# Stick-breaking scores taken over x: the key weights multiplied into the queries, four heads at a time

## Chip, cores and metric

One Trainium2 chip, the same program on 8 cores, each of which makes 64 of the 512 output rows. The metric is the device time in microseconds of the slowest core. The cores don't talk to each other; each streams all weights for itself.

## What is computed

One layer of a decoder: x of 512 x 1024 is normalised, projected, and goes through four mixers (mLSTM `a`, short convolution `b`, a state-space scan `c`, stick-breaking attention `d`) whose outputs are lifted, gated, summed and projected; then a gated feed-forward network with a convolution. The change touches mixer `d` alone:

```python
xn = rmsnorm(x, mix_norm_g[l]);  p = xn @ w_in[l]          # sq, sk, sv are columns of p, 4 heads of 128 each
z = einsum('bhtd,bhsd->bhts', qblk, kh)                    # qblk is scaled by 128 ** -0.5
mask = key_pos[None, :] < t_pos[:, None]
log_rest = where(mask, log_sigmoid(-z), 0.0)
R = cumsum(shifted by one key, over the keys, reverse=True)
A = where(mask, exp(log_sigmoid(z) + R), 0.0)
out = einsum('bhts,bhsd->bhtd', A, vh)
```

## The kernel before

Each core has the 512 rows of x up to its last one as keys, and 66 rows of its own (64 and 2 in front for the convolution) as queries. All large weights come from HBM through one stream of 170 units of 512 KB, 128 partitions x 1024 floats, issued by SP in the order of `ORDER`. Most units are **split**: ACT copies the unit to a rounded part `w_hi` (`hi_until`, L904 to 913), DVE subtracts it from the unit to get `w_lo` (`lo_until`, L1229 to 1236), and PE makes three fast multiplies (high x high, high x low, low x high) in place of one slow fp32 multiply. There are five places for such parts (`PARTS`). Units in `WHOLE` are used as they are, as plain fp32, where one multiply is two instructions.

**Buffers of the stream.** A unit lands in one of five buffers `raw`, in `raw_more` (eight, in the room of the normalised `xn_hi` and `xn_lo`, so only once those are done with), `raw_early`, `raw_spare` or `raw_late`. `ring_slots` (L164) picks each unit's buffer on the host. SP waits, in order, until the unit that had the buffer before is free: a split unit at its `w_lo`, a whole one when PE has used it (L482 to 498). `lead(u)` (L232) says how many units may be split by the time that u is used: at most five beyond it, and none whose buffer hangs on a later unit.

**The mixer** runs in 15 slots. In slot s PE takes batch s (four units, 24 split multiplies of 512 columns for the core's own rows: L550; a batch is a `row` batch for one mixer or a `gate` batch), then the small work of the mixers that is due, then `window(s + 1)`: 24 split multiplies of 512 columns that project all 512 keys to 128 features (L577). Windows 0 to 7 feed mixers `c` and `a`. Windows 8 to 11 are the keys of the four heads of `d`, `dk`. Slots 9 to 12 make one head's scores each (`d_score`, L748 to 758), ACT its softplus (L1094 to 1100), DVE the addition and the mask (L1488 to 1493), and the next slot PE its suffix sums over the keys into the same PSUM bank (L738 to 747), DVE the minimum (L1486) and ACT the exponential (L1093). In slots 11 and 12 PE sums x weighted with mixer `a`'s weights (`weighted_x`, `az`), which ACT's `z_put` takes out of PSUM; in slot 13 come the values of `a`, and after slot 14 `weighted_x` for `d` (`dz`), the lifts, the output projection and the feed-forward network.

Each engine does its instructions in the order in which the program lists them; the order by hand is the same loop over slots on PE (L626), ACT (L991) and DVE (L1310). PSUM has eight banks; `bank_plan` lists who has each one after whom, and `take` waits until the one before is read.

Of the kernel before, what the change touches and what calls it, by code (L numbers as in the profile page):

```python
# [53 lines left out]
X0, B0, AK0, DK0 = 0, 4, 6, 8  # L54
WINDOWS, SLOTS = 12, 15
# [77 lines left out]
WHOLE = [u for u in ORDER if u[0] in ("lift", "out") and u[-1] % 2 or u[0] == "up" and u[-1] == 3 or u[0] == "down" and u[1] >= NFF - 2 or u[0] == "value"]  # L133
# [21 lines left out]
LAST_WINDOW, LAST_BATCH = UNIT[("win", WINDOWS - 1)], UNIT[batch_units(BATCHES - 1)[-1]]  # L155
# [42 lines left out]
def bank_plan():  # L198
# [8 lines left out]
    plan["M2"] += ["g_u", "spread_rest0", "c_turn2", "a_score2", "d_score0", "d_score2", "a_sum"]  # L207
    plan["M3"] += ["n0", "n1", "g_rows", "spread_rest1", "c_turn3", "a_score3", "d_score1", "d_score3"]
# [35 lines left out]
def build(nc, w_stream, w_small, x_win, x_keys, x_own, x_tok, vecs, rows, final, consts, out_tok):  # L244
# [95 lines left out]
    dk = nc.alloc_sbuf_tensor_at("dk", [P, D_HEADS, T], F32, offset=FEAT)  # L340
# [3 lines left out]
    d_sp = nc.alloc_sbuf_tensor_at("d_sp", [P, D_HEADS, SC], F32, offset=WIN + 4 * 4 * T)  # L344
    d_w = nc.alloc_sbuf_tensor_at("d_w", [P, D_HEADS, SC], F32, offset=WIN + 4 * 4 * T + 4 * 4 * SC)
# [62 lines left out]
    def tiles_of(bank, n, width):  # L408
# [8 lines left out]
        a_exp a_scores a_z a_den_sum a_recip a_sq a_sum a_rstd ya_made d_scores d_log d_soft d_suffix d_exp d_w_made  # L417
# [47 lines left out]
    def _(sp):  # L465
# [6 lines left out]
        for n, u in enumerate(ORDER):  # L472
# [34 lines left out]
    def _(pool):  # L507
        pool.dma_start(ws_raw[:], w_small).then_inc(S["ws_loaded"], 16)
        pool.dma_start(row[:], rows).then_inc(S["row_loaded"], 16)
        pool.wait_ge(*read("d_score3"))  # L510
# [8 lines left out]
    def _(pe):  # L519
# [72 lines left out]
        def weighted_x(k, x, weights):  # L592


            ps = take(f"{x}z{k}")
            for j in range(NB):
                ins = pe.matmul(ps[:, 0:SC], keys[:, j, k * P:k * P + P], weights[:, :, j * OWN:j * OWN + OWN],
# [28 lines left out]
        for s in range(SLOTS):  # L626
# [158 lines left out]
        pe.wait_ge(S["d_w_made"], D_HEADS)  # L785
# [93 lines left out]
    def _(act):  # L879
# [111 lines left out]
        for s in range(SLOTS):  # L991
# [97 lines left out]
            if 10 <= s < 10 + D_HEADS:  # L1089
                q = s - 10  # L1090
                act.wait_ge(*read(f"d_score{q}"))
                table(EXP_LN)
                act.activation(d_w[:, q, :], d_w[:, q, :], ACT.Exp).then_inc(S["d_exp"], 1)  # L1093
            if 9 <= s < 9 + D_HEADS:  # L1094
                q = s - 9
                table(EXP_LN)
                act.wait_ge(S["d_scores"], q + 1)
                link(act.activation(d_w[:, q, :], ps_of(f"d_score{q}")[:, 0:SC], ACT.Abs))
                link(act.activation(d_w[:, q, :], d_w[:, q, :], ACT.Exp, scale=-1.0))
                act.activation(d_w[:, q, :], d_w[:, q, :], ACT.Ln, bias=one).then_inc(S["d_log"], 1)  # L1100
# [117 lines left out]
    def _(dve):  # L1218
# [91 lines left out]
        for s in range(SLOTS):  # L1310
# [7 lines left out]
            elif AK0 <= s < DK0:  # L1318
# [164 lines left out]
            if 10 <= s < 10 + D_HEADS:  # L1483
                q = s - 10
                dve.wait_ge(S["d_suffix"], q + 1)
                dve.tensor_scalar(d_w[:, q, :], ps_of(f"d_score{q}")[:, 0:SC], 0.0, None, op0=ALU.min)\  # L1486
                    .then_inc(freed(f"d_score{q}"), 1)
            if 9 <= s < 9 + D_HEADS:  # L1488
                q = s - 9
                dve.wait_ge(S["d_log"], q + 1)  # L1490
                link(dve.scalar_tensor_tensor(out=d_sp[:, q, :], in0=ps_of(f"d_score{q}")[:, 0:SC], scalar=0.0,
                                              in1=d_w[:, q, :], op0=ALU.max, op1=ALU.add))
                dve.tensor_tensor(d_sp[:, q, LAST], d_sp[:, q, LAST], strict, ALU.mult).then_inc(S["d_soft"], 1)
# [152 lines left out]
def lay_out(inputs):  # L1646
# [10 lines left out]
    windows = np.concatenate([cx[:, 0:768], ak, sk], axis=1)  # L1657
# [96 lines left out]
```

## Time and profile before

| | |
|---|---|
| median of 3 runs | 389.72 us (389.55 to 391.02) |
| the profiled execution | 388.85 us |
| its span on the slowest core, first to last instruction | 387.1 us (cores 383.0 to 387.1) |
| PE busy | 361.7 us, 93% |
| DVE busy, ACT busy | 263.9 us, 246.8 us |
| read from HBM | 94.86 MB, 246 GB/s over the span |
| granted TensorE clock, mean of the slowest core | 0.976 |

Times inside the execution are counted from the first instruction of the slowest core. A row of a timeline has the start, the length, the engine, the line, what is written from what, the shape and the count. Multiplies are pipelined: their recorded lengths overlap, and the distance between starts is what each takes of the engine.

The chain that ended last goes through the last units of the stream: DMA of `raw_more` from 347.9 us for 19.7 us, then PE's last multiplies, the last sums and the norm.

### The profile page before, as it was taken

To read this page: it belongs to the slowest core of one execution; us is meant where nothing else is said; L and a number is where in the kernel's file an instruction comes from. 1 tells how busy PE (TensorE), PEld (TensorE's weight loads), DVE (VectorE), ACT (ScalarE), POOL (GpSimd) and SP (SyncE) were. 2 spreads that over 40 slices of the span, in tenths; PEclk is the share of its full clock that TensorE was granted. 3 is DMA by queue.
4 is the path that set the end of the run, shared out by engine and by line. 5 is a ranking of instruction groups with operands and counts; after the bars stand their busy time and mean duration, and the time that the engine had idled before them with its cause. 6 is when DMAs were issued, how large, how long until landed. Compare 5 with 4: busy or idle time off the path is not lost. (4 is left out here: it accounts for less than half of the span.)

```text
span 387.1 us, 4772 instructions; the slowest of 8 cores (383.0 to 387.1 us)
## 1 busy us (share of the span) xinstructions
PE 361.7 (93%) x1707; PEld 242.9 (63%) x1707; DVE 263.9 (68%) x422; ACT 246.8 (64%) x369; POOL 3.0 (1%) x9
## 2 busy tenths in 40 slices
PE   0998699999999999989999999999999999999883
PEld 0765467776677678767787786844445465655460
DVE  2854898799597855487265421468457999999864
ACT  3867857877985535545676564132359998998752
POOL 1000000000000000000000000000010000000000
PEclk9999699999999999999999999999999999999969
DMA  7999579776369577168992996999889999999801
GB/s 226 326 337 340 179 196 276 235 221 216 107 193 289 175 213 220 55 203 287 317 323 67 286 328 225 306 325 336 276 250 292 314 325 335 346 329 315 265 10 27
DMA packets 26567, 95.70 MB, mean 247 GB/s; under 512 B 3022, under 2 KB 3166, under 8 KB 26544
## 3 DMA queue, kind: packets, MB, share of 16 engines
q1 hardware_dynamic: 26080, 94.39, 76.9%
q0 software_dynamic: 320, 0.87, 0.8%
q8 instruction: 14, 0.23, 0.2%
q10 hardware_dynamic: 144, 0.14, 0.1%
q14 instruction: 9, 0.07, 0.1%
HBM read 94.86 MB, written 0.26 MB: 246 GB/s over the span
## 5 line engine op out<-in xcount | busy, mean ns | idle before, releaser
L1234 DVE TENSOR_TENSOR w_lo<-raw,w_hi 128x1024 fp32r<-128x1024 f32 x83 | 99.1, 1220 | 31.7 <-ACT w_hi L912 31.5
L912 ACT ACTIVATE w_hi<-raw 128x1024 fp32r<-128x1024 f32 x83 | 85.9, 1053 | 25.4 <-PE ps_P L577 10.0
L577 PE MATMUL ps_P<-xn_hi,w_hi 128*128 128x512 f32 x96 | 40.9, 426 | 12.3 <-DVE xn_lo L1262 9.8
L550 PE MATMUL ps_O<-w_hi,xo_hi 128*66 128x512 f32 (+1 forms) x120 | 47.6, 396 | 0.0
L550 PE MATMUL ps_O<-w_lo,xo_hi 128*66 128x512 f32 (+1 forms) x120 | 47.2, 393 | 0.0
L550 PE MATMUL ps_O<-w_hi,xo_lo 128*66 128x512 f32 (+1 forms) x120 | 47.1, 392 | 0.0
L577 PE MATMUL ps_P<-xn_hi,w_lo 128*128 128x512 f32 x96 | 39.3, 409 | 0.0
L577 PE MATMUL ps_P<-xn_lo,w_hi 128*128 128x512 f32 x96 | 39.3, 409 | 0.0
L577 PEld LDWEIGHTS ps_P<-xn_hi,w_hi 128*128 128x128 f32 x96 | 19.3, 201 | 18.3 <-issue 11.2
L550 PE MATMUL ps_P<-w_hi,x_hi 128*66 128x512 f32 x66 | 27.7, 420 | 0.4 <-issue 0.3
L1234 DVE TENSOR_TENSOR w_lo<-raw_more,w_hi 128x1024 fp32r<-128x1024 f32 x20 | 24.1, 1216 | 5.5 <-ACT w_hi L912 5.4
L550 PE MATMUL ps_P<-w_lo,x_hi 128*66 128x512 f32 x66 | 26.0, 394 | 0.0
L550 PE MATMUL ps_P<-w_hi,x_lo 128*66 128x512 f32 x66 | 25.9, 393 | 0.0
L886 ACT ACT_TABLE_LOAD x17 | 21.8, 1283 | 2.9 <-DVE d_w L1486 1.4
L550 PEld LDWEIGHTS ps_O<-w_lo,xo_hi 128*66 128x66 f32 (+1 forms) x120 | 16.4, 137 | 11.2
L550 PEld LDWEIGHTS ps_O<-w_hi,xo_hi 128*66 128x66 f32 (+1 forms) x120 | 16.4, 137 | 10.6 <-DVE w_lo L1234 0.4
L550 PEld LDWEIGHTS ps_O<-w_hi,xo_lo 128*66 128x66 f32 (+1 forms) x120 | 16.4, 137 | 10.6
L912 ACT ACTIVATE w_hi<-raw_more 128x1024 fp32r<-128x1024 f32 x20 | 20.7, 1052 | 2.3 <-PE ps_O L550 1.3
L577 PEld LDWEIGHTS ps_P<-xn_lo,w_hi 128*128 128x128 f32 x96 | 19.2, 200 | 4.4
L577 PEld LDWEIGHTS ps_P<-xn_hi,w_lo 128*128 128x128 f32 x96 | 19.3, 201 | 3.8
L1239 DVE SCALAR_TENSOR_TENSOR f_cv<-ps_O,vec,f_cv 128x64 f32<-128x64 f32 x88 | 18.8, 276 | 2.3 <-ACT f_cv L1174 1.9
L863 PE MATMUL ps_M<-down_hi,h_parts 128*128 128x512 f32 x36 | 19.0, 529 | 0.0
(284 smaller groups left out, 597.4 us busy)
## 6 DMA issues: line engine op xcount, KB each, us to landing
raw<-w_stream SPq DMA_DIRECT2D x93, 512.0 KB, 6.3
raw_more<-w_stream SPq DMA_DIRECT2D x50, 512.0 KB, 10.1
raw_late<-w_stream SPq DMA_DIRECT2D x19, 512.0 KB, 8.7
xw<-x_win SPq DMA_DIRECT2D x4, 512.0 KB, 8.6
raw_early<-w_stream SPq DMA_DIRECT2D x4, 512.0 KB, 18.1
keys<-x_keys SPq DMA_DIRECT2D x4, 512.0 KB, 19.7
raw_spare<-w_stream SPq DMA_DIRECT2D x4, 512.0 KB, 10.6
cst<-consts SPq DMA_DIRECT2D x1, 497.5 KB, 15.6
```

What stands on the lines that cost most here:

```text
L550: ins = pe.matmul(ps[0:x.shape[-1], :], x[:, k0 + k, :], w[:, c], start=(first and k == 0 and q == 0), stop=(last and k == 1 and q == 2))
L577: ins = pe.matmul(ps[:, :], w[:, c], x[:, k, :], start=(k == 0 and q == 0), stop=(k == KD - 1 and q == 2))
L863: ins = pe.matmul(ps[:, :], h_parts[:, f, :], w[:, e * T:e * T + T], start=(f == 0 and q == 0), stop=False, skip_group_check=True)
L886: act.preload_act_table_set(name)
L912: act.activation(parts_of(u)[0], place, ACT.Copy).then_inc(S["hi_made"], 1)
L1234: dve.tensor_tensor(parts_of(u)[1], raw_of(u)[0], parts_of(u)[0].bitcast(F32), ALU.subtract)\
L1239: return dve.scalar_tensor_tensor(out=out, in0=x, scalar=w, in1=out, op0=ALU.mult, op1=ALU.add)
```

## The change

The scores of head h are q_h K_h^T with K_h = xn W_h. After the change the 128 columns of W_h come in transposed, as one whole unit `qk` a head, and PE multiplies the head's 66 queries by them: 1024 features x 66 queries, eight plain fp32 multiplies a head, in slot 8 (`D_QUERY`). ACT and DVE split the result into `qp_hi` and `qp_lo`. In slot 9 (`D_SCORE`) the scores of all four heads, 264 columns, are taken over x itself: for each of four blocks of 128 keys, eight feature blocks x three split multiplies with `xn_hi` or `xn_lo` as weights. ACT scales them by the keys' norm on the way out of PSUM, and makes the softplus of all heads and keys in three passes over 1056 elements. In slot 10 (`D_SUM`) the suffix sums are made a key block at a time for all heads. Key windows 8 to 11 are gone, and with them four split units; the four `qk` units stand behind batch 8 in the stream. `raw_more` opens when the scores are made.

```diff
-X0, B0, AK0, DK0 = 0, 4, 6, 8
-WINDOWS, SLOTS = 12, 15
+X0, B0, AK0 = 0, 4, 6
+WINDOWS, SLOTS = 8, 15
+D_QUERY, D_SCORE, D_SUM = 8, 9, 10
...
 def slot_units(s):
-    return batch_units(s) + ([("win", s + 1)] if s + 1 < WINDOWS else []) + ([("value", n) for n in range(4)] if s == 13 else [])
+    return batch_units(s) + ([("win", s + 1)] if s + 1 < WINDOWS else []) + ([("value", n) for n in range(4)] if s == 13 else []) + ([("qk", h) for h in range(D_HEADS)] if s == D_QUERY else [])
...
-WHOLE = [u for u in ORDER if ... or u[0] == "value"]
+WHOLE = [u for u in ORDER if ... or u[0] in ("value", "qk")]
...
-LAST_WINDOW, LAST_BATCH = UNIT[("win", WINDOWS - 1)], UNIT[batch_units(BATCHES - 1)[-1]]
+PAST_SCORES, LAST_BATCH = UNIT[batch_units(D_SUM)[0]], UNIT[batch_units(BATCHES - 1)[-1]]
...
-    last.update({RING + r: (LAST_WINDOW, 0) for r in range(EXTRA)})
+    last.update({RING + r: (PAST_SCORES, 0) for r in range(EXTRA)})
...
-    plan["M2"] += [..., "a_score2", "d_score0", "d_score2", "a_sum"]
-    plan["M3"] += [..., "a_score3", "d_score1", "d_score3"]
+    plan["M2"] += [..., "a_score2", "d_score2", "d_sum2", "a_sum"]
+    plan["M3"] += [..., "a_score3", "d_score3", "d_sum3"]
+    for e in range(2):
+        plan[f"P{e}"] += [f"qk{2 * h + e}" for h in range(D_HEADS)] + [f"d_score{e}", f"d_sum{e}"]
...
-    dk = nc.alloc_sbuf_tensor_at("dk", [P, D_HEADS, T], F32, offset=FEAT)
+    qp_hi = nc.alloc_sbuf_tensor_at("qp_hi", [P, KD, SC], F32R, offset=FEAT)
+    qp_lo = nc.alloc_sbuf_tensor_at("qp_lo", [P, KD, SC], F32R, offset=FEAT + 4 * KD * SC)
+    d_s = nc.alloc_sbuf_tensor_at("d_s", [P, NB, SC], F32, offset=WIN)
...
 # SP, gate of the raw_more buffers
-                sp.wait_ge(S["split_used"], USED[ORDER[LAST_WINDOW]])
+                sp.wait_ge(S["d_scores"], NB)
...
 # PE
-            if 10 <= s < 10 + D_HEADS:
-                q = s - 10
-                ps = ps_of(f"d_score{q}")
-                pe.wait_ge(S["d_soft"], q + 1)
-                pe.matmul(ps[:, 0:SC], neg_tri, d_sp[:, q, :], start=False, stop=False, skip_group_check=True)
-                for j in range(1, NB):
-                    ins = pe.matmul(ps[:, 0:SC - j * OWN], neg_ones, d_sp[:, q, j * OWN:SC], start=False, ...)
-                ins.then_inc(S["d_suffix"], 1)
-            if 9 <= s < 9 + D_HEADS:
-                q = s - 9
-                ps = take(f"d_score{q}")
+            if s == D_QUERY:
                 pe.wait_ge(*read(f"turned{B_DQ}"))
-                pe.wait_ge(*read(f"win{DK0 + q}"))
+                for i in range(D_HEADS):
+                    w = arrived(("qk", i))
+                    for e in range(2):
+                        ps = take(f"qk{2 * i + e}")
+                        for k in range(4):
+                            ins = pe.matmul(ps[:, k * OWN:k * OWN + OWN], w[:, (4 * e + k) * P:(4 * e + k) * P + P], dq[:, i, :],
+                                            start=True, stop=True)
+                        if e == 0:
+                            ins.then_inc(S["qk"], 1)
+                    ins.then_inc(S["split_used"], 1)
+            if s == D_SCORE:
+                pe.wait_ge(*read(f"qk{2 * D_HEADS - 2}"))
+                pe.wait_ge(*read(f"qk{2 * D_HEADS - 1}"))
                 for j in range(NB):
-                    ins = pe.matmul(ps[:, j * OWN:j * OWN + OWN], dk[:, q, j * P:j * P + P], dq[:, q, :], ...)
-                ins.then_inc(S["d_scores"], 1)
+                    ps = take(f"d_score{j}")
+                    c = slice(j * P, j * P + P)
+                    for k in range(KD):
+                        for q, (x, w) in enumerate(((xn_hi, qp_hi), (xn_hi, qp_lo), (xn_lo, qp_hi))):
+                            ins = pe.matmul(ps[:, 0:SC], x[:, k, c], w[:, k, :], start=(k == 0 and q == 0),
+                                            stop=(k == KD - 1 and q == 2))
+                    ins.then_inc(S["d_scores"], 1)
+            if s == D_SUM:
+                pe.wait_ge(S["d_soft"], 1)
+                for j in reversed(range(NB)):
+                    ps = take(f"d_sum{j}")
+                    ins = pe.matmul(ps[:, 0:SC], neg_tri, d_sp[:, j, :], start=True, stop=(j == NB - 1))
+                    for i in range(j + 1, NB):
+                        ins = pe.matmul(ps[:, 0:SC], neg_ones, d_sp[:, i, :], start=False, stop=(i == NB - 1))
+                    ins.then_inc(S["d_suffix"], 1)
...
-        pe.wait_ge(S["d_w_made"], D_HEADS)
+        pe.wait_ge(S["d_w_made"], 1)
...
 # ACT, in place of Abs, Exp, Ln and Exp a head in slots 9 to 13
+            if s in (D_QUERY, D_SCORE, D_SUM):
+                hi_until(lead(batch_units(b)[3]))
+            if s == D_QUERY:
+                for n in range(2 * D_HEADS):
+                    i, e = n // 2, n % 2
+                    ...
+                    act.activation(qp_hi[:, 4 * e:4 * e + 4, i * OWN:i * OWN + OWN], tiles_of(PLACE[f"qk{n}"][0], 4, OWN),
+                                   ACT.Copy).then_inc(S["qk_hi"], 1)
+            if s == D_SCORE:
                 table(EXP_LN)
+                for j in range(NB):
+                    act.wait_ge(S["d_scores"], j + 1)
+                    act.activation(d_s[:, j, :], ps_of(f"d_score{j}")[:, 0:SC], ACT.Copy, scale=r_key[:, 1, j:j + 1])\
+                        .then_inc(freed(f"d_score{j}"), 1)
+                ...
+                link(act.activation(d_w[:], d_s[:], ACT.Abs))
+                link(act.activation(d_w[:], d_w[:], ACT.Exp, scale=-1.0))
+                act.activation(d_w[:], d_w[:], ACT.Ln, bias=one).then_inc(S["d_log"], 1)
+            if s == D_SUM:
                 table(EXP_LN)
+                act.wait_ge(S["d_arg"], 1)
+                act.activation(d_w[:], d_w[:], ACT.Exp).then_inc(S["d_exp"], 1)
...
 # DVE, in place of the steps a head in slots 9 to 13
-            elif DK0 <= s < WINDOWS:
-                window_scaled(s, dk[:, s - DK0, :])
...
+            if s in (D_QUERY, D_SCORE, D_SUM):
+                lo_until(lead(batch_units(s)[3]))
+            if s == D_QUERY:
+                for n in range(2 * D_HEADS):
+                    i, e = n // 2, n % 2
+                    dve.wait_ge(S["qk_hi"], n + 1)
+                    q = (slice(None), slice(4 * e, 4 * e + 4), slice(i * OWN, i * OWN + OWN))
+                    dve.tensor_tensor(qp_lo[q], tiles_of(PLACE[f"qk{n}"][0], 4, OWN), qp_hi[q].bitcast(F32), ALU.subtract)\
+                        .then_inc(freed(f"qk{n}"), 1)
+            if s == D_SCORE:
+                dve.wait_ge(S["d_log"], 1)
+                link(dve.scalar_tensor_tensor(out=d_sp[:], in0=d_s[:], scalar=0.0, in1=d_w[:], op0=ALU.max, op1=ALU.add))
+                dve.tensor_tensor(..., strict..., ALU.mult).then_inc(S["d_soft"], 1)
+            if s == D_SUM:
+                for n, j in enumerate(reversed(range(NB))):
+                    dve.wait_ge(S["d_suffix"], n + 1)
+                    dve.tensor_tensor(d_w[:, j, :], ps_of(f"d_sum{j}")[:, 0:SC], d_s[:, j, :], ALU.add)\
+                        .then_inc(freed(f"d_sum{j}"), 1)
+                ...
+                dve.tensor_scalar(d_w[:], d_w[:], 0.0, None, op0=ALU.min).then_inc(S["d_arg"], 1)
+            if s == D_SUM + 1:
+                dve.wait_ge(S["d_exp"], 1)
+                dve.tensor_tensor(..., strict..., ALU.mult).then_inc(S["d_w_made"], 1)
...
 # host
+        elif u[0] == "qk":
+            stream[n] = sk[:, P * u[1]:P * u[1] + P].T
```

## Rows read from the trace of the kernel before

**Rows 1.** Page: busy time and share; granted clock in 40 slices, in tenths.

```profile
PE 361.7 (93%) x1707; PEld 242.9 (63%) x1707; DVE 263.9 (68%) x422; ACT 246.8 (64%) x369; POOL 3.0 (1%) x9
...
PEclk9999699999999999999999999999999999999969
```

**Rows 2.** Who PE waited for from 100 to 282 us: total, times, longest.

```profile
PE ps_P L577 <- DVE w_lo L1234: 1.0, 1, 1.0
```

**Rows 3.** Timeline of PE: windows 7 to 11 and what lies around them.

```profile
123.54 0.50 PE L577 MATMUL ps_P<-xn_hi,w_hi 128*128 128x512 f32 x1
...
129.10 0.41 PE L634 MATMUL ps_O<-cst,rows_tok 66*128 66x66 f32 x4
...
136.02 0.50 PE L577 MATMUL ps_P<-xn_hi,w_hi 128*128 128x512 f32 x1
...
141.64 0.39 PE L550 MATMUL ps_O<-w_hi,xo_hi 128*70 128x512 f32 x1
...
149.91 1.11 PE L756 MATMUL ps_M<-dq,dk 128*128 128x66 f32 x8
150.83 0.48 PE L577 MATMUL ps_P<-xn_hi,w_hi 128*128 128x512 f32 x1
...
156.37 0.39 PE L550 MATMUL ps_O<-w_hi,xo_hi 128*66 128x512 f32 x1
...
161.90 0.41 PE L653 MATMUL ps_M<-cst,bcx_tok 70*128 70x70 f32 x4
...
163.04 0.66 PE L743 MATMUL ps_M<-d_sp,cst 128*128 128x264 f32 x2
...
164.27 1.06 PE L756 MATMUL ps_M<-dq,dk 128*128 128x66 f32 x8
166.30 0.47 PE L577 MATMUL ps_P<-xn_hi,w_hi 128*128 128x512 f32 x1 [0.97 <-DVE w_lo L1234]
```

**Rows 4.** Stretches: length, busy time by engine, granted clock, DMA share, GB/s.

```profile
94.48:101.64 7.16, 7.16 (x25) 5.70 (x25) 6.32 (x8) 6.96 (x10) 0.00 (x0) 0.76 0.72 221
...
266.00:290.00 24.00, 23.59 (x91) 10.98 (x90) 13.27 (x22) 10.10 (x25) 1.05 (x2) 1.00 0.88 273
290.00:350.00 60.00, 59.47 (x253) 34.30 (x252) 55.75 (x106) 54.54 (x94) 0.00 (x0) 1.00 0.99 324
```

**Rows 5.** ACT's groups, 80 to 240 us: busy us, mean ns, idle before.

```profile
L912 ACT ACTIVATE w_hi<-raw 128x1024 fp32r<-128x1024 f32 x48 | 49.7, 1054 | 15.8 <-PE ps_P L577 6.8 <-PE ps_O L550 5.0 <-DMA raw<-w_stream 3.8
...
L988 ACT ACTIVATE z<-ps_P,vec 128x264 f32<-128x264 f32 x16 | 7.6, 476 | 13.1 <-PE ps_P L597 13.1
...
L1098 ACT ACTIVATE d_w<-ps_M 128x264 f32<-128x264 f32 x4 | 1.5, 377 | 0.0
```

**Rows 6.** DVE's groups, 80 to 240 us.

```profile
L1234 DVE TENSOR_TENSOR w_lo<-raw,w_hi 128x1024 fp32r<-128x1024 f32 x46 | 55.0, 1221 | 23.1 <-ACT w_hi L912 23.0
...
L1463 DVE TENSOR_TENSOR ec<-ec,cbm 128x1056 f32<-128x1056 f32 x2 | 2.4, 1244 | 0.0
...
L1468 DVE TENSOR_TENSOR ea<-ea,ps_M 128x264 f32<-128x264 f32 x4 | 1.5, 422 | 0.1
```

**Rows 7.** Timeline of PE: plain fp32 multiplies of 66 and of 264 columns.

```profile
120.67 1.90 PE L714 MATMUL ps_M<-ct,bt 128*128 128x66 f32 x16
122.50 1.11 PE L588 MATMUL ps_M<-aq,ak 64*128 64x66 f32 x16
...
181.54 7.28 PE L597 MATMUL ps_P<-ea,keys 128*128 128x264 f32 x32
```

**Rows 8.** DMA issues at 132.2, and 133.2 to 138.3 us: median to landing.

```profile
raw<-w_stream SPq DMA_DIRECT2D x1, 512.0 KB, 3.2
...
raw<-w_stream SPq DMA_DIRECT2D x4, 512.0 KB, 6.0
```

**Rows 9.** Page: weight loads of 128 and of 66 columns; busy, mean ns, idle before.

```profile
L577 PEld LDWEIGHTS ps_P<-xn_hi,w_hi 128*128 128x128 f32 x96 | 19.3, 201 | 18.3 <-issue 11.2
...
L550 PEld LDWEIGHTS ps_O<-w_lo,xo_hi 128*66 128x66 f32 (+1 forms) x120 | 16.4, 137 | 11.2
```

More of the change, by code:

```diff
@@ L129 @@
 UNIT = {u: n for n, u in enumerate(ORDER)}
-WHOLE = [u for u in ORDER if u[0] in ("lift", "out") and u[-1] % 2 or u[0] == "up" and u[-1] == 3 or u[0] == "down" and u[1] >= NFF - 2 or u[0] == "value"]
+WHOLE = [u for u in ORDER if u[0] in ("lift", "out") and u[-1] % 2 or u[0] == "up" and u[-1] == 3 or u[0] == "down" and u[1] >= NFF - 2 or u[0] in ("value", "qk")]
 SPLITS = [u for u in ORDER if u not in WHOLE]
@@ L509, in _ @@
         pool.dma_start(row[:], rows).then_inc(S["row_loaded"], 16)
-        pool.wait_ge(*read("d_score3"))
+        pool.wait_ge(S["d_scores"], NB)
         pool.dma_start(x_own_tok[:], x_tok).then_inc(S["tok_loaded"], 16)
@@ L596, in weighted_x @@
             for j in range(NB):
-                ins = pe.matmul(ps[:, 0:SC], keys[:, j, k * P:k * P + P], weights[:, :, j * OWN:j * OWN + OWN],
+                ins = pe.matmul(ps[:, 0:SC], keys[:, j, k * P:k * P + P], weights[:, :, j * OWN:j * OWN + OWN] if x == "a" else weights[:, j, :],
                                 start=(j == 0), stop=(j == NB - 1))
@@ L1088, in _ @@
                 rstd(rs_c[:], "c_sum", OWN, 4 * P).then_inc(S["c_rstd"], 1)
-            if 10 <= s < 10 + D_HEADS:
-                q = s - 10
-                act.wait_ge(*read(f"d_score{q}"))
-                table(EXP_LN)
-                act.activation(d_w[:, q, :], d_w[:, q, :], ACT.Exp).then_inc(S["d_exp"], 1)
-            if 9 <= s < 9 + D_HEADS:
-                q = s - 9
+            if s in (D_QUERY, D_SCORE, D_SUM):
[3 more added lines that the diff above has]
+                    i, e = n // 2, n % 2
+                    if e == 0:
+                        act.wait_ge(S["qk"], i + 1)
+                    else:
+                        act.wait_ge(S["split_used"], USED[("qk", i)])
+                    act.activation(qp_hi[:, 4 * e:4 * e + 4, i * OWN:i * OWN + OWN], tiles_of(PLACE[f"qk{n}"][0], 4, OWN),
+                                   ACT.Copy).then_inc(S["qk_hi"], 1)
+            if s == D_SCORE:
+                table(EXP_LN)
+                for j in range(NB):
+                    act.wait_ge(S["d_scores"], j + 1)
+                    act.activation(d_s[:, j, :], ps_of(f"d_score{j}")[:, 0:SC], ACT.Copy, scale=r_key[:, 1, j:j + 1])\
+                        .then_inc(freed(f"d_score{j}"), 1)
+                for j in range(NB):
+                    act.wait_ge(*read(f"d_score{j}"))
+                link(act.activation(d_w[:], d_s[:], ACT.Abs))
+                link(act.activation(d_w[:], d_w[:], ACT.Exp, scale=-1.0))
+                act.activation(d_w[:], d_w[:], ACT.Ln, bias=one).then_inc(S["d_log"], 1)
+            if s == D_SUM:
                 table(EXP_LN)
[L1097 to L1100, printed above, removed]
+                act.wait_ge(S["d_arg"], 1)
+                act.activation(d_w[:], d_w[:], ACT.Exp).then_inc(S["d_exp"], 1)
             if s in (11, 12):
@@ L1482, in _ @@
                     scaled(yc[:, c, :], zs[:, c, :], gain(V_CNG, c), rs_c[:]).then_inc(S["yc_made"], 1)
[L1483 to L1493, printed above, removed]
@@ new lines, in _ @@
+            if s == D_SUM:
[3 more added lines that the diff above has]
+                        .then_inc(freed(f"d_sum{j}"), 1)
+                for j in range(NB):
+                    dve.wait_ge(*read(f"d_sum{j}"))
+                dve.tensor_scalar(d_w[:], d_w[:], 0.0, None, op0=ALU.min).then_inc(S["d_arg"], 1)
+            if s == D_SUM + 1:
+                dve.wait_ge(S["d_exp"], 1)
+                dve.tensor_tensor(d_w[:, NB - 1, :].rearrange("p (h t) -> p h t", t=OWN),
+                                  d_w[:, NB - 1, :].rearrange("p (h t) -> p h t", t=OWN),
+                                  strict.unsqueeze(1).to_broadcast([P, D_HEADS, OWN]), ALU.mult).then_inc(S["d_w_made"], 1)
@@ L1655, in slabs @@
         return np.ascontiguousarray(w.reshape(k // P, P, n).transpose(1, 0, 2)).reshape(P, -1)
-    windows = np.concatenate([cx[:, 0:768], ak, sk], axis=1)
+    windows = np.concatenate([cx[:, 0:768], ak], axis=1)
     values = np.concatenate([av, sv], axis=1)
```

23 lines of the change are left out of this document (9 added, 14 removed).

## The prediction

> **What bounds the kernel now.** I read the page first: TensorE is counted busy for 93% of the span and its granted clock is at the higher level (2.4 GHz) in nearly every slice [rows 1]. Busy time of pipelined multiplies overstates, so next comes the timeline of PE, where the distance from one start to the next tells what an instruction costs. From slot 6 to the output projection PE waits once, 1.0 us for a split in slot 10 [rows 2], and else the starts follow each other without a hole [rows 3]. Whatever leaves PE's queue in slots 7 to 13 leaves the path, and whatever it has to wait for there is added. Last come the stretches: from 290 to 350 us the DMA engines are busy for 0.99 of the time at 324 GB/s, from 266 to 290 for 0.88 [rows 4]. So the tail is bound by the weight stream, and a gain made in the mixer arrives only if the stream moves with it.
>
> **What leaves PE.** Key windows 8 to 11 of 24 multiplies each: 129.10 - 123.54 = 5.56, 141.64 - 136.02 = 5.62, 156.37 - 150.83 = 5.54, and a fourth like them: together 22.3 us [rows 3]. Four heads of scores at 150.83 - 149.91 = 0.92: 3.7. Four suffix sums: the first took 164.27 - 163.04 = 1.23, so 4.8 at about 1.2 each. The one wait, 1.0. Sum 31.8 us. ACT and DVE also lose four splits (1.05 and 1.22 us each, [rows 5, 6]), which are under PE's work and worth nothing by themselves.
>
> **What PE gets.** The three new kinds have no exact row.
> - D_QUERY: 32 fp32 multiplies of 66 columns, two instructions each, on 128x128 weights. The B-by-C multiplies have that form: 16 in 122.50 - 120.67 = 1.83, 114 ns each [rows 7]. 64 x 0.114 = 7.3 us.
> - D_SCORE: 96 split multiplies of 264 columns. No row has a split multiply under 512 columns. If the price goes by columns, it is 231 ns x 264/512 = 119 ns (a window is 24 in 5.55, [rows 3]); it can't fall below 114, where 128 columns of weights alone set the pace [rows 7]. If a price were fixed by the number of instructions it would be 231. An fp32 instruction of the same 264 columns costs 7.28/32 = 227 ns [rows 7], but passes the array at half the speed per column. I take 118, beside the two rows that bound it from below: 96 x 0.118 = 11.3 us, between 10.9 and 22.2.
> - D_SUM: 10 fp32 multiplies of 264 columns, 20 instructions x 0.227 = 4.5 us [rows 7].
>
> Together 23.1, so 8.7 us less work on PE if nothing waits.
>
> **What PE will wait for.** Three places, in the trace's own clock.
>
> *In D_QUERY.* It starts where window 9 did, minus window 8: 136.02 - 5.56 = 130.5. Two PSUM banks take turns, and one comes free only after ACT's copy (0.38, [rows 5]) and DVE's subtraction (0.42, [rows 6]). One round is fill 8 x 0.114 = 0.91, end of the last multiply 0.17 after its successor's slot, copy 0.38, subtraction 0.42, hand-overs 0.15: 2.05, against 1.82 for two fills. The first round is 0.5 later, since both engines first finish unit (row 9, 0), and three more rounds each lose 0.23: 0.5 + 3 x 0.23 = 1.2 us. D_QUERY ends at 130.5 + 8.5 = 139.0.
>
> *In batch 9.* This is the term that the description doesn't show. The host code of the ring can be worked out. The four qk units go in whole and keep four of the five ring buffers until PE has used them; before, each of those places fell free at its split. By the planner's lead, the splits made ahead at the end of slot 8 reach through (row 9, 3) before and only to (row 9, 0) after. So (row 9, 1) is split only behind ACT's and DVE's whole D_QUERY work: last copy at 139.6, w_hi 1.05, w_lo 1.22 [rows 5, 6], ready at 141.9; PE wants it at 139.0 + 1.4 = 140.4: wait 1.5. (row 9, 3) takes the buffer that the split of (row 9, 1) frees, so its DMA is issued at 141.9. A single unit on an empty queue landed 3.2 us after issue, one of a burst of four 6.0 [rows 8]; the queue is empty then, so 145.1, + 1.05 + 1.22 + hand-overs = 147.5. PE has finished three units by 144.7: wait 2.8. SP waits on that same split, and behind it stand (row 10, 0) and all later units; they land by 152, are split by 158, and PE wants them at 163, so that costs nothing. Sum 4.3 us, 7.1 with the slow landing.
>
> *Around D_SUM.* After the last score ACT copies 0.38, then Abs, Exp and Ln over 1056 elements, and DVE adds and masks: 0.38 + 3 x 1.09 (ACT takes 1054 ns for 1024, [rows 5]) + 0.1 + 1.24 + 0.42 [rows 6] + 0.4 of hand-overs = 5.8 us. Cover: batch 10, 161.90 - 156.37 = 5.5, and the transposes and sum behind it, 163.04 - 161.90 = 1.1: 6.6 [rows 3]. Covered by 0.8; were the cover gone it would cost 5.8. Then ACT stops at the wait for d_arg until DVE has made the convolution taps, five splits and the sums, near 180.2. Queued behind that wait on ACT are the exponential (1.09), three splits (3.2), the put of batch 11's rows and the first z_put (0.48, [rows 5]), done at about 185.7; PE wants that bank at 185.2. Wait 0.5 us, 0 to 1. The last mask of d_w is wanted only by the weighted sums after slot 14, and is free.
>
> Waits: 1.2 + 4.3 + 0.5 = 6.0. **Net: 31.8 - 23.1 - 6.0 = 2.7 us.**
>
> **Does it reach the end?** The stream has 170 units of 512 KB before and after. From (lift 4, 1) on the ring gives each unit practically the same gate as before: the four late buffers open with the weighted sums, the spare ones with the last batch. At 266 to 290 us the DMA engines have 0.12 of their time left [rows 4], since SP waits for buffers that PE frees. So the saturated stretch begins 2.7 us sooner, with the same units outstanding, and the last landing moves by as much. I carry the whole 2.7. The earlier opening of raw_more is worth nothing: SP takes its units in order, and (gate 5, 1), ahead of the first raw_more unit, waits for the split of (row 11, 0) near 172.7.
>
> The profiled execution took 388.85, with 387.1 between its first and last instruction; the median of the three timed runs is 389.72, 0.87 above it, and the difference is subtracted from the median: 389.72 - 2.7 = **387.0 us**.
>
> **Rivals.**
> - *No stall at batch 9* (the split or the DMA is further ahead than I read). Gain 2.7 + 4.3 = 7.0: 382.7. Against it stands that ACT's program has the copies ahead of the splits. Chance 0.10.
> - *The clock falls.* D_QUERY and batch 9 leave PE idle for a third of 18 us. In window 6, right after slot 5's spread multiplies, which have only 4 and 12 rows, the grant fell to 1.2 GHz for a part: the same 24 multiplies took 7.16 in place of 5.56, mean clock 0.76 [rows 3, 4]. Price 1.6, or the slow landing's 2.8: 388.6 to 389.8. Chance 0.22.
> - *The tail keeps its time*, because the stream is saturated: 389.7. For it speaks the 0.99, against it the 0.88 just before [rows 4]. Chance 0.10.
> - *Slower: the weight loads don't hide.* D_SCORE streams half as long per load as a window. If a load could start only when the multiply before it is through, each of the 96 would cost 114 + 119 = 233 ns, 22.4 us, 11.1 more than taken: 389.7 - 2.7 + 11.1 = 398.1. It decides from 11.3 + 2.7 = 14.0 us on, 146 ns an instruction. Against it: a load of 66 columns is recorded at 137 ns, one of 128 at 201 [rows 9], yet both kinds of multiply follow each other at 231 (156.37 to 161.90 and the windows, [rows 3]), so the load is under the stream there. Whether it still fits under half the stream no row shows. Chance 0.13.
>
> A rule bears on this last one: the Trainium skill, page "TensorE: Matmul & The Clock Gate", section "The mechanism", says that a weight load overlaps a multiply in flight only where the row groups differ. All rows of the array are used here, so by that rule the slower rival would be the forecast. The equal spacing of the two kinds speaks against it, at 512 columns.
>
> **How the numbers follow.** The forecast has 0.45. Its own range is 386.0 to 388.2: D_SCORE at 114 to 124 ns is -0.4 to +0.6, the wait at az 0.5 either way. A measurement of this kernel can tell about 0.5% from no change, 1.95 us: faster is under 387.8. Faster: the first rival's 0.10 and 0.39 of the forecast, 0.49. Same: 0.06 of the forecast, 0.22, 0.10: 0.38. Slower: 0.13. The range leaves out the slower rival and the end of the first one: 384.0 to 391.0.
>
> **What would show it.** 24 multiplies of a D_SCORE block in 2.8 us (5.5 would be the slower rival); D_QUERY in 8.5; in batch 9 a hole of 1.5 before the second unit and 2.8 before the fourth, put down to w_lo; no hole before D_SUM; slot 12 starting near 189.2 against 188.7, and slot 14 2.7 sooner; the last landing and the end sooner by the same. If the landings stay where they are while slot 14 is sooner, the tail was the step that failed.

## The result, and the profile after

The kernel after took 395.43 us (median of 10 runs), the kernel before 390.52 on the same chip: a ratio of 1.0113, 95% interval 1.0085 to 1.0142. The ratio isn't that of the two medians: it is taken over single runs, and the one run of each series in the chip's slower state (417.57 and 432.93 us) is left out of it. The kernel is slower by 1.1%, where 387.0 had been forecast. In a later series (the run after_again below) the ratio was 1.0063, 1.0045 to 1.0080. The profiled execution took 391.63 us.

The page, its rows for [rows 1]: PE is busy for 2 us less, and in the two slices from 136 to 156 us (5 and 8), where D_QUERY and batch 9 lie, the granted clock of the slowest core, core 5, is down. The 2 us aren't the work that left PE, since core 5 did a part of it at the lower clock; on core 2, which didn't, PE is busy for 352.8 us, 7.4 less than the same core before.

```profile
PE 359.5 (92%) x1727; PEld 242.4 (62%) x1727; DVE 258.8 (66%) x414; ACT 238.8 (61%) x361; POOL 3.0 (1%) x9
...
PEclk9999699999999958999999999999999999999988
```

The view by cores of the same execution: span and mean granted clock.

```profile
core 0: 389.5 us, clock 0.990
core 1: 383.5 us, clock 0.983
core 2: 380.9 us, clock 0.986
core 3: 383.9 us, clock 0.990
core 4: 382.8 us, clock 0.991
core 5: 389.8 us, clock 0.966
core 6: 385.7 us, clock 0.975
core 7: 384.1 us, clock 0.983
```

Before, the cores lay within 383.0 to 387.1. Now core 2 is 4.4 us sooner than its 385.3, and core 5 is 3.2 later than its 386.6. The kernel is timed by the slowest core, so both have to be explained. In the other runs it is other cores that are late.

**An undisturbed core keeps the ledger.** (The ledger is the prediction's sum.) Timeline of PE on core 2: D_QUERY (L753), the three units of batch 9 that follow a hole, c_y (L734), the first and the 25th score multiply (L767), the suffix sums (L775), the first a and d weighted sums (L604).

```profile
128.82 2.00 PE L753 MATMUL ps_P<-dq,raw 128*128 128x66 f32 x16
131.33 6.21 PE L753 MATMUL ps_P<-dq,raw 128*128 128x66 f32 x48 [0.51 <-DVE qp_lo L1522]
137.34 0.43 PE L556 MATMUL ps_O<-w_hi,xo_hi 128*70 128x512 f32 x1
...
140.22 0.46 PE L556 MATMUL ps_O<-w_hi,xo_hi 128*70 128x512 f32 x1 [1.31 <-DVE w_lo L1268]
...
145.85 0.45 PE L556 MATMUL ps_O<-w_hi,xo_hi 128*70 128x512 f32 x1 [2.62 <-DVE w_lo L1268]
...
147.39 2.72 PE L734 MATMUL ps_M<-ec,xdt 128*64 128x66 f32 x64
150.04 0.39 PE L767 MATMUL ps_P<-qp_hi,xn_hi 128*128 128x264 f32 x1
...
153.05 0.28 PE L767 MATMUL ps_P<-qp_hi,xn_hi 128*128 128x264 f32 x1
...
168.42 1.11 PE L775 MATMUL ps_M<-d_sp,cst 128*128 128x264 f32 x4
...
172.92 0.41 PE L641 MATMUL ps_O<-cst,rows_tok 66*128 66x66 f32 x4
...
180.49 0.83 PE L604 MATMUL ps_P<-ea,keys 128*128 128x264 f32 x3
...
219.08 1.28 PE L604 MATMUL ps_P<-d_w,keys 128*128 128x264 f32 x5
```

Read the distances between starts: D_QUERY 137.34 - 128.82 = 8.52 (forecast 8.5), the holes in batch 9 1.31 and 2.62 (1.5 and 2.8), a block of 24 scores 3.01, and 122 ns between most of their starts, so 11.7 for the four (11.3), the sums 172.92 - 168.42 = 4.50 (4.5).

**A disturbed core.** The same places on core 5.

```profile
131.35 2.00 PE L753 MATMUL ps_P<-dq,raw 128*128 128x66 f32 x16
133.86 9.77 PE L753 MATMUL ps_P<-dq,raw 128*128 128x66 f32 x48 [0.51 <-DVE qp_lo L1522]
143.38 0.68 PE L556 MATMUL ps_O<-w_hi,xo_hi 128*70 128x512 f32 x1
...
152.48 0.46 PE L556 MATMUL ps_O<-w_hi,xo_hi 128*70 128x512 f32 x1 [2.28 <-DVE w_lo L1268]
...
154.03 1.15 PE L734 MATMUL ps_M<-ec,xdt 128*64 128x66 f32 x23
```

Stretches of core 5 (columns as in [rows 4]): D_QUERY, the part of it and of batch 9 at the lower level, and the tail.

```profile
131.35:143.38 12.03, 11.52 (x66) 11.41 (x65) 4.84 (x10) 3.44 (x8) 0.00 (x0) 0.64 0.26 89
...
134.60:148.30 13.70, 13.58 (x54) 11.26 (x54) 4.96 (x8) 4.24 (x8) 0.00 (x0) 0.50 0.28 86
...
290.00:350.00 60.00, 59.33 (x252) 33.77 (x251) 54.55 (x107) 54.20 (x94) 0.00 (x0) 1.00 0.99 323
```

From 134.6 us, 0.7 us after the hole of 0.51, the grant is 0.50 for 13.7 us: 1.2 GHz. The multiplies are the same; D_QUERY takes 12.03 in place of 8.52. Waits of PE from 100 to 282 us on core 5 (total, times, longest) show a second thing, a wait for ACT's copies (z):

```profile
PE ps_O L556 <- DVE w_lo L1268: 3.8, 2, 2.3
PE ps_P L604 <- ACT z L1008: 1.7, 1, 1.7
PE ps_P L753 <- DVE qp_lo L1522: 0.5, 1, 0.5
```

The wait for z is at the start of the d weighted sums. Three cores of the kernel before have it too, for 0.4 to 0.9 us; it has grown. ACT's timeline on core 5 there: it stands 2.52 us for the landing of (lift 4, 0), and the copies of the sums are queued behind.

```profile
229.62 1.06 ACT L932 ACTIVATE w_hi<-raw 128x1024 fp32r<-128x1024 f32 x1 [2.52 <-DMA raw<-w_stream]
230.58 0.83 ACT L1008 ACTIVATE z<-ps_P,vec 128x264 f32<-128x264 f32 x2
```

Core 0 shows a third: D_QUERY took 8.52 there, but (row 9, 3) landed 5.5 us after its issue, where it took 3.3 on core 2. Issues at 142.5 us on core 0, median to landing, and the hole that PE then has:

```profile
raw<-w_stream SPq DMA_DIRECT2D x1, 512.0 KB, 5.5
```

```profile
150.41 0.70 PE L556 MATMUL ps_O<-w_hi,xo_hi 128*70 128x512 f32 x1 [4.86 <-DVE w_lo L1268]
150.90 0.63 PE L556 MATMUL ps_O<-w_hi,xo_lo 128*70 128x512 f32 x1
151.33 0.63 PE L556 MATMUL ps_O<-w_lo,xo_hi 128*70 128x512 f32 x1
```

Behind this hole the clock is down on core 0 as well. The multiplies of the last unit start 0.43 us apart, 0.23 on core 2, and the stretch at the lower level is 6.8 us long:

```profile
149.21:156.03 6.82, 5.62 (x49) 4.13 (x50) 5.42 (x5) 3.17 (x3) 0.00 (x0) 0.50 0.82 226
```

Of the 4.7 us that core 0 loses to core 2 from the end of D_QUERY to the first score, the longer hole is 2.2 and the clock 2.4. So the second slowest core didn't fall in D_QUERY; it fell behind a late landing.

The difference of core 5 to core 2 adds up: it enters D_QUERY 2.5 us later (such a spread is there before, too), 3.5 in D_QUERY, 0.6 in batch 9, 1.6 in the d weighted sums (15.98 and 14.41), 0.6 in the last stage: 8.8 of 389.8 - 380.9 = 8.9.

### The profile page after: what moved, and what is told of

It is laid out like the page before. It is cut to its first block and busy times, and to the rows that moved or that the text cites. A ratio compares the mean times of both kernels' runs of the same rounds, so it can differ in the third digit from the quotient of the medians.

```text
span 389.8 us, 4794 instructions; the slowest of 8 cores (380.9 to 389.8 us)
## 1 busy us (share of the span) xinstructions
PE 359.5 (92%) x1727; PEld 242.4 (62%) x1727; DVE 258.8 (66%) x414; ACT 238.8 (61%) x361; POOL 3.0 (1%) x9
## 5 line engine op out<-in xcount | busy, mean ns | idle before, releaser
L1268 DVE TENSOR_TENSOR w_lo<-raw,w_hi 128x1024 fp32r<-128x1024 f32 x76 | 90.5, 1219 | 32.8 <-ACT w_hi L932 32.6
L932 ACT ACTIVATE w_hi<-raw 128x1024 fp32r<-128x1024 f32 x76 | 77.7, 1051 | 24.8 <-DMA raw<-w_stream 11.6
L583 PE MATMUL ps_P<-xn_hi,w_hi 128*128 128x512 f32 x64 | 27.7, 434 | 13.3 <-DVE xn_lo L1296 11.7
L1268 DVE TENSOR_TENSOR w_lo<-raw_more,w_hi 128x1024 fp32r<-128x1024 f32 x23 | 27.7, 1219 | 10.3 <-ACT w_hi L932 10.2
L583 PE MATMUL ps_P<-xn_hi,w_lo 128*128 128x512 f32 x64 | 26.7, 418 | 0.0
L583 PE MATMUL ps_P<-xn_lo,w_hi 128*128 128x512 f32 x64 | 26.4, 413 | 0.0
L932 ACT ACTIVATE w_hi<-raw_more 128x1024 fp32r<-128x1024 f32 x23 | 23.8, 1051 | 1.9 <-PE ps_P L556 1.0
L583 PEld LDWEIGHTS ps_P<-xn_hi,w_hi 128*128 128x128 f32 x64 | 13.1, 204 | 17.3 <-issue 12.0
L604 PE MATMUL ps_P<-d_w,keys 128*128 128x264 f32 x64 | 14.7, 388 | 1.7 <-ACT z L1008 1.7
L1008 ACT ACTIVATE z<-ps_P,vec 128x264 f32<-128x264 f32 x16 | 7.5, 477 | 12.6 <-PE ps_P L604 12.6
## 6 DMA issues: line engine op xcount, KB each, us to landing
raw_more<-w_stream SPq DMA_DIRECT2D x51, 512.0 KB, 10.2
```

The lines of the kernel that those rows point to most:

```text
L583: ins = pe.matmul(ps[:, :], w[:, c], x[:, k, :], start=(k == 0 and q == 0), stop=(k == KD - 1 and q == 2))
L932: act.activation(parts_of(u)[0], place, ACT.Copy).then_inc(S["hi_made"], 1)
L1008: act.activation(z[:, k, :], ps_of(f"{x}z{k}")[:, 0:SC], ACT.Identity, scale=gain(V_MIX, k))\
L1268: dve.tensor_tensor(parts_of(u)[1], raw_of(u)[0], parts_of(u)[0].bitcast(F32), ALU.subtract)\
```

## The experiments

Theory 1: the granted clock falls because PE stands still in D_QUERY and batch 9. Theory 2: landings hold PE up and the clock only follows. Theory 3: the longer wait at the d weighted sums is the main loss. Each ratio is to the kernel before in the same series, on the same chip; the series ran on several chips, so ratios compare better than times. The middle columns are over the cores of all runs that the ratio uses: the share with a mean granted clock under 0.975 (none in the kernel before), the median core, and the median of the slowest core, each with the kernel before behind the stroke. The last is how many of the eight profiled cores fell to the lower grant inside D_QUERY (10.8 us or more in place of 8.5 or less).

| run | ratio, 95% interval | under 0.975 | median core | slowest | fell |
|---|---|---|---|---|---|
| after_again | 1.0063, 1.0045 to 1.0080 | 0.42 | 385.7 / 385.5 | 390.3 / 388.1 | 4 |
| dz_cap | 1.0014, 0.9988 to 1.0039 | 0.53 | 385.8 / 387.0 | 390.2 / 389.7 | 6 |
| fill_all | 0.9945, 0.9915 to 0.9974 | 0 | 384.6 / 387.0 | 388.0 / 389.7 | 0 |
| fill_cap | 0.9957, 0.9936 to 0.9979 | 0 | 382.8 / 385.5 | 386.5 / 388.1 | 0 |
| fill_cap_again | 0.9948, 0.9923 to 0.9974 | 0 | 383.8 / 386.9 | 388.0 / 389.5 | 0 |
| fill_query_cap | 0.9986, 0.9965 to 1.0008 | 0.09 | 383.6 / 385.5 | 387.5 / 388.1 | 0 |
| fill_batch_cap | 1.0018, 0.9998 to 1.0039 | 0.40 | 385.8 / 385.5 | 389.2 / 388.1 | 5 |
| fill_thin_cap | 0.9973, 0.9950 to 0.9996 | 0.01 | 383.8 / 386.9 | 388.6 / 389.5 | 0 |
| fill_front_cap | 0.9964, 0.9945 to 0.9983 | 0 | 384.0 / 386.9 | 388.3 / 389.5 | 0 |
| split_first_cap | 0.9978, 0.9947 to 1.0009 | 0.14 | 385.3 / 387.3 | 389.2 / 389.9 | 0 |
| weave | 0.9817, 0.9768 to 0.9867 | 0 | 379.2 / 387.0 | 383.1 / 389.7 | 0 |
| weave_cap | 0.9725, 0.9691 to 0.9760 | 0 | 377.6 / 387.0 | 379.1 / 389.7 | 0 |

**Fill the holes.**

```diff
+        def fill(columns):
+            for n in columns:
+                pe.matmul(PS["M3"][:, 0:n], xn_hi[:, 0, 0:P], xn_hi[:, 0, 0:n], start=True, stop=True)
...
             for q, u in enumerate(batch_units(b)):
+                if b == D_SCORE:
+                    fill({1: (512, 512, 512, 512, 512), 3: (512, 512, 512, 512, 512, 512, 512, 512, 512, 512, 512)}.get(q, ()))
...
+                pe.wait_ge(*read("a_score3"))
                 for i in range(D_HEADS):
+                    fill({1: (512, 512), 2: (256,), 3: (256,)}.get(i, ()))
```

(The added wait is for the bank M3, into which the fillers go; it is in fill_batch_cap too, where the clock falls.)

> The kernel after, with extra multiplies of x by itself (512 columns, 231 ns each, into a bank that nobody reads) put into the holes that its trace shows: two behind the first round of D_QUERY (hole 0.51 us), half of one behind the next two (0.15 each), five before the second unit of batch 9 (1.31) and eleven before the fourth (2.62). Work is added and none removed; the ring, the splits and the landings stay as they are. Theory 1, the clock: the grant falls because PE stands still in these holes, on other cores in every run, and the slowest of eight counts. Then no core shows a grant at the lower level between 100 and 365 us, the cores end within 380.5 to 385 us of span, and the time is 384 to 387.5. Theory 2, the ring: late landings differ from core to core and hold PE up, the clock only follows. Then fillers change nothing: 393 to 397, with the waits for w_lo behind the fillers on the slow cores.

More work made the kernel faster: 389.98 us, 0.9945. No core is under 0.975, and D_QUERY takes 8.52 on all eight. That is theory 1 for the falls in D_QUERY, and against theory 2, which expected no change. The time is 2.5 us over what theory 1 gave, though, 1.1 of which goes with the chip (the kernel before takes 391.7 there, 390.5 in the first series): three cores still lose 0.9 to 1.6 us at the d weighted sums and up to 1.4 in batch 9 behind landings of 4.0 to 4.7 us.

**The wait at the d weighted sums.**

```diff
+def split_ahead(s):
+    n = lead(batch_units(s)[3])
+    return min(n, NTH[("lift", 4, 0)]) if s == SLOTS - 1 else n
...
-            hi_until(lead(batch_units(b)[3]))
+            hi_until(split_ahead(b))
```

(behind the last slot, and the same for DVE.)

> The kernel after, with one bound changed: ACT and DVE make the split of (lift 4, 0) only behind the copies of the d weighted sums, as before the change. Theory 3, the gate that was called practically the same: the wait of 1.7 us for ACT's copies at the start of the d weighted sums, seen on cores 0 and 5, goes, their 64 instructions take 14.1 to 14.5 us on every core, and the time falls by 1 to 1.7 from 395.4, to about 394. If that wait were the main loss, the time would come to 390 or less. Theory 1 (clock) and theory 2 (ring) expect 393 to 396 and the grant falling in D_QUERY or batch 9 as in the kernel after.

The wait is gone: the 64 multiplies take 14.0 us on every core, where they took up to 16.0. The clock falls as in the kernel after on half of the cores. The ratio is 1.0014 against 1.0063 and 1.0113 in other series, 0.5 to 1% or 2 to 4 us where 1 to 1.7 was expected. These are different series, so that isn't a clean measure of the bound. The traces show the wait and its end; theory 3 has a part. That it is the smaller one is seen in a later series: there the bound and the fillers of batch 9 together take the slowest core from 390.3 to 389.2 (after_again, fill_batch_cap), and the fillers of D_QUERY then take it to 386.5 (fill_cap).

> The kernel after itself, unchanged, on the chip of the next three runs, as their measure: 393 to 396, half of its cores with a mean grant under 0.975, the median core near 386 and the slowest near 393.

The unchanged kernel was better than expected here, 392.2; the shares and the median core came out as expected.

> Both repairs at once: the fillers of fill_all in D_QUERY and batch 9, and the bound of dz_cap on the split of (lift 4, 0). If the clock and the new wait are the whole of what went wrong, nothing but the forecast's own ledger is left: every core follows the undisturbed one, 380.5 to 384.5 us, no mean grant under 0.975, and the time is 384 to 387, 1.2 to 1.8% under the kernel before. If there is a third cause, the slowest core stays at 386 or above, as in fill_all (388).

The median core is 2.7 us sooner than that of the kernel before, which is the forecast's ledger (3.1 in fill_cap_again). The slowest is only 1.6 sooner, so there is a third cause. It is the landing: on core 7, the slowest profiled one, (row 9, 3) took 5.5 us, so that a hole of 2.3 was left behind the fillers, the grant fell for 3.4 us there, and batch 9 took 13.5 us in place of 10.1. In this part the clock does follow the landing, as theory 2 has it. In fill_cap_again, fill_thin_cap and fill_front_cap, too, the slowest profiled core is one on which (row 9, 3) took 5.1 to 5.3 us and the grant fell behind the hole.

**Which hole?**

> As fill_cap, but with the fillers of D_QUERY alone; the holes of 1.3 and 2.6 us in batch 9 stay. If the holes of batch 9 bring the clock down, the falls stay on a third to a half of the cores and the time is 390 to 392, as with the bound alone. If the holes in D_QUERY's thin multiplies bring it down, no core falls and the time is that of fill_cap.

> As fill_cap, but with the fillers of batch 9 alone; the holes of 0.5 and 0.15 us in D_QUERY stay. If the holes of batch 9 bring the clock down, the falls are gone or rare and the time is 385 to 388. If D_QUERY brings it down, a third to a half of the cores still fall and the time is 389 to 392.

The falls in D_QUERY come from its short holes, not from the long ones. Closing the holes of batch 9 alone, 1.3 and 2.6 us, left the share at 0.40; closing those of D_QUERY alone, 0.5 and 0.15, took it to 0.09. But the long holes bring the clock down as well, for a shorter time, which hardly moves the mean grant of a run. In fill_query_cap seven of the eight profiled cores fell at or behind the hole ahead of the fourth unit, six for 3.4 us and one for 6.8. The stretch of core 2 there:

```profile
148.02:151.40 3.38, 3.38 (x18) 1.90 (x17) 0.78 (x1) 1.49 (x2) 0.00 (x0) 0.50 0.99 265
```

Over the five runs that leave these holes open (after, after_again, dz_cap, fill_query_cap, split_first_cap) it is 18 of the 28 cores that came through D_QUERY without a fall. From the start of batch 9 to the first score, the hole ahead of the fourth unit taken off, they need 1.3 to 1.5 us more than core 2 of the kernel after (2.2 to 2.5 on the three with 6.8). The slowest core of fill_query_cap is 1.0 us over that of fill_cap.

**Hole, or thin work?** In fill_thin_cap, `fill` in D_QUERY is replaced by multiplies of dq, of D_QUERY's own form; in fill_front_cap all its wide fillers stand before the first round.

> As fill_cap, but the holes of D_QUERY are closed with multiplies of its own thin form (fp32, 66 columns, two instructions of 114 ns each: two multiplies behind the first round, one behind each of the next two) in place of 512-column ones. If it is the standing still that brings the clock down, closed holes suffice: share of cores with a mean grant under 0.975 near 0, D_QUERY with its fillers at 8.6 us, and the time that of fill_cap, 0.995 of the kernel before. If it is how thin the work is, the falls come back on a third or more of the cores, as in fill_batch_cap (0.40), and the ratio is 1.00 or more.

> The same wide multiplies as fill_cap has in D_QUERY, but all of them ahead of its first round, so that its holes (0.5, 0.15, 0.15 us) stay open; they cost 0.7 us by themselves. If open holes bring the clock down, the share of cores under 0.975 stays near that of fill_batch_cap (0.40), and the ratio is 1.00 or a little above. If wide columns near the thin work are what keeps it up, the share is near 0 and the time is fill_cap's and 0.7 us, ratio 0.997.

> The kernel of fill_cap on the same chip as these two, as their measure: ratio 0.994 to 0.998, no mean grant under 0.975, the median core 2.7 us sooner than that of the kernel before.

Thin work in the hole does as well as wide work: 0.01, no fall in D_QUERY. fill_front_cap didn't test what it was made for. D_QUERY starts 0.7 us later there, ACT and DVE are through with (row 9, 0) by then, and on seven of eight cores the first hole shrank to 0.15 by itself; on the eighth it stayed at 0.50, with wide multiplies just ahead, and that core didn't fall either.

The next run closes the hole with no filler: the split of (row 9, 0) is made earlier.

```diff
-            hi_until(lead(batch_units(b)[2]))
+            hi_until(lead(batch_units(b)[3 if s == D_QUERY else 2]))
```

(and the same for DVE, with the bound of dz_cap.)

> No filler at all, and no work added: with the bound of dz_cap, ACT and DVE make the split of (row 9, 0) ahead of their last work of slot 8 in place of ahead of D_QUERY's copies. That closes the first hole of D_QUERY (0.51 to about 0.15 us, D_QUERY 8.05 us in place of 8.52); the holes of 0.15 and those of 1.3 and 2.6 in batch 9 stay, and the same thin multiplies. If the hole of 0.51 decides, no core falls to the lower grant inside D_QUERY, the share of cores with a mean grant under 0.975 is about that of fill_query_cap (0.09), and the ratio is 0.996 to 0.999. If it takes filling work, wide or thin, to hold the clock, the falls in D_QUERY stay on 0.4 to 0.5 of the cores and the ratio is 1.000 to 1.003.

D_QUERY took 8.16 on all eight cores, its timeline without the break that core 5 shows above. Timeline of PE on its core 2:

```profile
134.31 8.35 PE L759 MATMUL ps_P<-dq,raw 128*128 128x66 f32 x64
142.47 0.43 PE L562 MATMUL ps_O<-w_hi,xo_hi 128*70 128x512 f32 x1
```

No fall in D_QUERY. The holes of batch 9 stay, and four of the eight cores fell there. So the hole of 0.51 decides on the falls in D_QUERY: in the four runs that have it with nothing wide ahead (after with 2 cores, after_again, dz_cap, fill_batch_cap), 17 of 32 profiled cores fell in D_QUERY; in the six that close it, none of 48.

**Take turns.**

```diff
     order = [("win", 0)] + [u for s in range(SLOTS) for u in slot_units(s)]
+    n = order.index(("qk", 0))
+    order[n:n + 2 * D_HEADS] = [u for i in range(D_HEADS) for u in (("qk", i), ("row", D_SCORE, i))]
...
                     ins.then_inc(S["split_used"], 1)
+                    rows_of(ps9, ("row", D_SCORE, i), xo_hi, xo_lo, 2 * i, i == 0, i == D_HEADS - 1)
...
+                    if e:
+                        hi_until(lead(("qk", i)))
```

(in place of batch 9's own loop; DVE likewise; before the scores both split on through (row 10, 3).)

> The four rounds of D_QUERY and the four units of batch 9 take turns on PE and in the stream (head 0, unit 0, head 1, unit 1, ...), and ACT and DVE make the next splits between the rounds; nothing else is changed. The fill of a round (1.82 us) and a unit (1.40 us) lie over the hand-over of the banks, and no four whole units hold the ring together. Theory 1 and 2 both expect the holes gone: the stretch takes 12.9 us in place of 18.6, and an undisturbed core that ends at 381 would end near 375.5 if the tail follows, the time 377 to 381. Theory 1 adds that no core shows the lower grant between 100 and 365 us and that the cores lie within 4 us of each other; by theory 2 they scatter less only where landings are early. If the tail has a floor of its own (DMA engines busy 0.99), the cores end at 380 to 383 although slot 14 is 5 us sooner.

> The kernel of weave with the bound of dz_cap too: the split of (lift 4, 0) only behind the copies of the d weighted sums. Theory 3 expects 0 to 1.7 us less than weave, on the cores whose (lift 4, 0) lands late; if that unit lands in time in weave, both agree within 0.5 us.

Timeline of PE on core 2 of weave_cap, rounds (L763) and units (L564) in turn, and its stretch; then its slices of the granted clock.

```profile
131.92 2.00 PE L763 MATMUL ps_P<-dq,raw 128*128 128x66 f32 x16
133.72 0.42 PE L564 MATMUL ps_O<-w_hi,xo_hi 128*70 128x512 f32 x1
...
135.15 1.90 PE L763 MATMUL ps_P<-dq,raw 128*128 128x66 f32 x16
136.85 0.43 PE L564 MATMUL ps_O<-w_hi,xo_hi 128*70 128x512 f32 x1
...
144.63 1.55 PE L743 MATMUL ps_M<-ec,xdt 128*64 128x66 f32 x35
```

```profile
131.90:144.62 12.72, 12.72 (x90) 10.40 (x88) 6.68 (x12) 5.94 (x11) 0.00 (x0) 1.00 0.45 130
```

```profile
PEclk9999799999899999999999999999999999999998
```

The stretch takes 12.7 us on all eight cores, none of which falls in it, 18.1 to 24.5 in the versions with separate stages, and the 64 multiplies of the d weighted sums 14.0. From their start to the end it is 161.5 to 162.7 us here; in the kernel before it was 161.5 to 163.5. So a tail whose DMA engines are busy for 0.99 of the time came forward by the whole 9.4 us of the median core (387.0 to 377.6): it has no floor of its own in this range.

weave was 385.1, not 377 to 381, and weave_cap 4.2 us better where 0 to 1.7 was expected. The same mistake twice: I took the wait for (lift 4, 0) as fixed. PE arrives 5.9 us sooner, the unit doesn't land as much sooner, and the d weighted sums took up to 18.1 us. ACT on core 2 of weave waits twice:

```profile
218.25 1.06 ACT L937 ACTIVATE w_hi<-raw 128x1024 fp32r<-128x1024 f32 x1 [0.65 <-DMA raw<-w_stream]
221.51 1.06 ACT L937 ACTIVATE w_hi<-raw 128x1024 fp32r<-128x1024 f32 x1 [2.20 <-DMA raw<-w_stream]
222.47 0.84 ACT L1013 ACTIVATE z<-ps_P,vec 128x264 f32<-128x264 f32 x2
```

## Why the prediction was wrong

- **What leaves PE and what it gets** held on an undisturbed core: D_QUERY 8.52, the sums 4.50, scores at 122 ns an instruction (118 taken). A weight load of 128 columns is recorded at 188 ns there, longer than the 122 between starts, so the loads hide at half the stream as well. The slower rival falls. The Trainium skill, page "TensorE: Matmul & The Clock Gate", section "The mechanism", lets a weight load overlap a multiply in flight only where the row groups differ; the 122 ns decide against that rule here.
- **The waits in D_QUERY and batch 9** were right in place and size (1.31 and 2.62 for 1.5 and 2.8) where the unit landed in 3.3 us. The 0.5 at az didn't come: those sums start at 180.49 behind the sum before them, and run through with no wait.
- **The tail moving in lockstep** held, and its rival ("keeps its time") fell: with the clock and the wait mended, the median core gained 2.7 us, the whole net. That it agrees to the tenth is partly luck: the scores cost 0.4 more than the sum has, the waits in batch 9 0.4 less, and the 0.5 at az didn't come, which makes 3.2 (fill_cap_again has 3.1).
- **The rival "the clock falls"** is what happened, and the step that failed. The sum has nothing for the clock, and the rival had 1.6 us and a chance of 0.22, as for one core. The 1.6 is about what a fall behind the long hole of batch 9 costs (1.3 to 1.5). On a core that is hit in D_QUERY, that stage alone grows by 2.3 to 4.1 us (10.8 to 12.6 for 8.52). And the metric is the slowest of eight: with 15 of 32 profiled cores spared there, all eight would be spared in 0.47 to the 8th, 0.2% of executions, if they fall independently. It had to be in the forecast with its full price. I also missed the dearer hole: I looked at the third of 18 us that PE idles, but the falls in D_QUERY hang on the 0.5 us behind its first round of thin multiplies, which had been counted as 0.5 us of wait and nothing else.
- **The landing of (row 9, 3)** was taken at 3.2, from the row that was nearest. Over the 88 profiled cores of the versions with separate stages it took 3.1 to 5.8, median 3.6, and 5.0 or more on 13. The slowest core pays the long end, and the fall of the clock behind it.
- **"Practically the same gate"** was a step that I didn't take far enough. The host code of the ring, evaluated for both kernels, swaps the gates of (lift 4, 0) and (lift 4, 1): the split of (lift 4, 0) now falls among what ACT and DVE do before the copies of the d weighted sums. That is 0 to 1.9 us on a core (0 to 1.1 in the kernel before), and 0.9% in the version that takes turns.

Sum for the slowest core, in the series of after_again: before 388.1, after 390.3, with the clock held and the gate mended 386.5. Of the 3.8 us between the last two, 2.7 hang on the holes of D_QUERY: fill_batch_cap, which is fill_cap with those open, has 389.2. The other 1.1 are the bound and the holes of batch 9 together. How they divide stays open: the bound makes no measurable difference where all holes are filled (0.9945 without it, 0.9957 and 0.9948 with it).

## What to carry to other kernels

Where a kernel is timed by the slowest of several cores, price what strikes single cores by its full size and by the chance that any of them is struck, and take the long end of a landing, not the nearest row. Before thin multiplies are put in a stretch of their own, look for wide work that doesn't depend on them and let the two take turns: here each covered the other's hand-overs, no hole was left, and none of 16 profiled cores (weave and weave_cap) fell there. When a change alters the units of a ring, compare the gate of every later unit, and what is queued behind each split, not only the units beside the change.

## What the runs showed of the hardware that was not expected

A hole of 0.51 us among fp32 multiplies of 66 columns preceded a fall to 1.2 GHz on 17 of 32 profiled cores, which lasted 10.2 or 13.7 us and cost 2.3 to 4.1. Holes of 1.3 and then 2.5 to 4.9 us between 512-column multiplies of 231 ns preceded a fall on 18 of 28 cores, too, but it lasted 3.4 us on 15 of them (6.8 on three) and cost 1.3 to 1.5 (2.2 to 2.5). So the shorter hole, among thin work, went with the longer fall. Thin or wide multiplies in the hole of 0.51, 0.46 us of them, stopped the fall in D_QUERY on all 40 profiled cores that had them. Why the same hole spares the other 15 cores stays open, and so does why a single 512 KB transfer that is issued to an empty queue (the next follows 1.1 us behind) lands after 3.1 us on one core and 5.8 on another.
